# Two heads side by side in a prompt-attention stage, with one dense accumulator, and four smaller reorderings

### What is the reference?

```
def rms_norm(x, g): y = x32 * rsqrt(mean(x32*x32) + EPS); return y * g
layer A: u, v, gate = split(rms_norm(h) @ w_in_a); s = mix(layer_norm(v)); h += (u * s * silu(gate)) @ w_out_a
embed:   h += (p[i] @ w_ple[i]) * sigmoid(rms_norm(h) @ w_gate[i])
k, v   = split(rms_norm(h) @ w_kv)
layer B: q, gate = split(rms_norm(h) @ w_in_b)
         z = q k^T * scale + bias;  mask = k_pos < q_pos
         log_1mb = where(mask, log_sigmoid(-z), 0); after = suffix sum of log_1mb over keys
         w = where(mask, exp(log_sigmoid(z) + after), 0);  h += ((w v) * silu(gate)) @ w_out_b
embed again, final rms_norm
```

### What does the change do?

The edits, by place:

- Start. DVE takes `bn_stats` of the loaded rows of x (mean square = variance + mean squared, a value for each token), ACT and DVE make the root on five columns, DVE writes it on a diagonal, and TensorE spreads it to all partitions with a ones matrix after the first dense panel. ACT, not DVE, copies x to `h`. The transposes of the spatial weights move behind the first four value panels.
- Gains. For all panels but those of keys, values, queries and gates of attention, POOL no longer multiplies the gain into the weights; ACT and DVE multiply it into `act_hi` and `act_lo` while they split. `w_hi` then waits for the load itself.
- Attention. A round is now one key block for both heads, four rounds for a pair. Logits of the two heads stand next to each other on TensorE (rows 0 to 63 and 64 to 127 of the array), likewise the values (columns 0 to 63 and 64 to 127). Logits are issued a round ahead, in a ring of four banks: `zb[0]`, `zb[1]` and the two banks of `acc[1]`. So `acc[0]` is the only dense accumulator, and `take_dense` waits until the panel before is evacuated. The prompt's transposed keys and values go through their own bank; those of the sampled rows are done for all pairs at once in the last `pair_step`.
- Sample stage. values(b-1) is loaded after keys(b), each as soon as its own buffer is free. SP waits with the store of the sampled keys, ahead of the first cache loads, until they are transposed.

```diff
 # start, DVE
-            for c in range(TT):
-                t = turn()
-                dve.tensor_copy(h[...], t[...]).then_inc(acc_read, 1)
+            for c in range(TT):
+                dve.wait_ge(x_in[c], 16)
+                for c2 in range(2):
+                    ins = dve.bn_stats(bst[0:n, c, c2, :], x_nat[0:n, c, c2 * 512:(c2 + 1) * 512])
...
+            dve.wait_ge(x_root, 2)
+            newton(ln_s[:, 1, :], ln_s[:, 0, :], ln_s[:, 2, :])
+            for c in range(TT):
+                ins = dve.tensor_scalar(diag[0:n, c, 0:n], ident[0:n, 0:n], ln_s[0:n, 1, c:c + 1], None, ALU.mult)
+            for n in range(KT):
+                lo_x(n, 0, None, g_norm_c[0])
...
+            dve.wait_ge(rinv_full, 1)
+            dve.tensor_copy(rinv[:, 0:TP], zb[0][:, 0:TP])
 # ACT, a panel's rounding and the activations' split
-                act.wait_ge(raw_scaled, panel.now(1))
+                if scaled(panel.before + panel.here):
+                    act.wait_ge(raw_scaled, panel.now(1 - END_PL0))
+                else:
+                    act.wait_ge(raw_in[s], panel.lap(SLOTS) * 16 + 16)
+                    nc.scalar.activation(act_hi[into][:, sl(n), :], h[:, sl(n), :], ACT.Identity,
+                                         scale=gain[:, sl(n)]).then_inc(x_hi, 1)
 # TensorE, attention
+        z_ring = [zb, [acc[1][:, 0, :], acc[1][:, 1, :]]]
+        o_bank, turn_bank = ob
+            def take_dense():
+                pe.wait_ge(acc_read, accs.now(2))
+                accs.step()
+                return acc[0]
+            def logits(j, par):
+                for e in range(2):
+                    if not (blk.reg is None and blk.now() < 4):
+                        pe.wait_ge(exp_done, blk.now(-3))
+                    blk.step()
+                for e in range(2):
+                    r = slice(e * DH, (e + 1) * DH)
+                    pe.matmul(z_ring[j % 2][e][:, 0:w], kt_t[r, par, kb * P:(kb + 1) * P], qt_t[r, par, kb * P:TP], ...)
+                for e in range(2):
+                    pe.matmul(z_ring[j % 2][e][:, 0:P], ident_b[:, :], unseen[:, :], ...).then_inc(z_full, 1)
+            def values(j, par):
+                for e in range(2):
+                    r = slice(e * DH, (e + 1) * DH)
+                    mm = pe.matmul(o_bank[r, kb * P:TP], vb_nat[:, par, kb, r], wts[:, e, 0:w], ...)
+            def pair_step(par, dense, att, prev, first=False):
+                for j in range(QB):
+                    if dense:
+                        pe.wait_ge(lo_made, panel.now(1))
+                        t = take_dense()
+                        products(t, s, act_hi[1], act_lo[1], range(0, KT // 2), True, False, split)
+                    if att and j < QB - 1:
+                        logits(j + 1, 1 - par)
+                    if dense and j == QB - 1:
+                        logits(0, par)
+                    if dense:
+                        products(t, s, act_hi[1], act_lo[1], range(KT // 2, KT), False, True, ...).then_inc(panel_done, 1)
+                    if att and j > 0:
+                        values(j - 1, 1 - par)
+                    if prev and j == 0:
+                        values(QB - 1, par)
+                    if dense and j == 1:
+                        turn_prompt(kt_t[:, par, :])
+                    if dense and j == 2:
+                        turn_prompt(vt_t[:, :])
+                    if att:
+                        after(j, 1 - par)
+                    if not dense and j < 2:
+                        turn_sample((kts, vts)[j])
+                if not dense:
+                    values(QB - 1, 1 - par)
 # DVE, a round
+                for j in range(QB):
+                    if att and j < QB - 1:
+                        relu_z(j + 1, i - 1)
+                    if dense and j == QB - 1:
+                        relu_z(0, i)
+                    if dense:
+                        evacuate(j, i, par, att)
+                    if dense and j == QB - 1:
+                        softplus(0, par)
+                    if att and j < QB - 1:
+                        softplus(j + 1, 1 - par)
+                    if dense:
+                        split_next()
+                    if prev and j == 0:
+                        out_gated(par)
+                    if prev and j == 1:
+                        out_low(i - 2)
...
+                    if not dense and j < 2:
+                        turned_sample((ks_nat, vs_nat)[j])
 # ACT, a round
+                    if att and j < QB - 1:
+                        logs(j + 1, i - 1)
+                    if dense and j == QB - 1:
+                        logs(0, i)
+                    if dense:
+                        split_next()
+                    if att:
+                        weights(j, i - 1)
+                    if j == 0 and prev:
+                        out_hi(i - 2)
 # SP, sample stage
+            sp.wait_ge(acc_read, ACC_S + 2)
+            sp.dma_start(k_sample.rearrange("b q h d -> (b q) (h d)"), ks_nat[:, :]).then_inc(ks_out, 16)
...
-            for b in range(2, NB):
-                sp.wait_ge(keyed, (b - 1) * KEYS)
-                load_keys(b)
-                sp.wait_ge(v_full, (b - 1) * 2)
-                load_values(b)
+            for b in range(2, NB + 1):
+                if b < NB:
+                    sp.wait_ge(keyed, (b - 1) * KEYS)
+                    load_keys(b)
+                if b > 2:
+                    sp.wait_ge(v_full, (b - 2) * 2)
+                    load_values(b - 1)
```

More of the change, by code:

```diff
@@ L770, in embed @@
                 squares(KT - 1, True)
-            embed()
+            panel.step(END_PL0)
+            embed(0)
             turns[0] = NP - 1
@@ L1009, in pair_step @@
                         opair.step()
                         out_hi(i - 2)
-                if att and not dense:
-                    weights(2 * QB - 1, i - 1)
-                    opair.step()
-                    out_hi(i - 1)
                 if dense:
-                    accs.step(6)
+                    accs.step(4)
                     act.wait_ge(acc_read, accs.now(2))
@@ L1288, in _ @@
             wblk, opair = Count(), Count()
-            def logits(n, par):
-                e, kb = n // QB, QB - 1 - n % QB
-                w = (QB - kb) * P
-                if not (blk.reg is None and blk.now() < 2):
-                    pe.wait_ge(exp_done, blk.now(-1))
-                r = slice(e * DH, (e + 1) * DH)
-                pe.matmul(zb[n % 2][:, 0:w], kt_t[r, par, kb * P:(kb + 1) * P], qt_t[r, par, kb * P:TP],
-                          start=True, stop=False, skip_group_check=True)
-                pe.matmul(zb[n % 2][:, 0:P], ident_b[:, :], unseen[:, :], start=False, stop=False,
-                          skip_group_check=True).then_inc(z_full, 1)
-                blk.step()
@@ L1348, in pair_step @@
-                        if n % 2 == 1:
-                            mm.then_inc(panel_done, 1)
-                            panel.step()
-                    if att and n < 2 * QB - 1 and (n > 0 or prev):
-                        logits(n + 1, 1 - par)
-                    if att and (n > 0 or prev):
-                        values((n - 1) % (2 * QB), 1 - par if n > 0 else par)
-                    if att and n == 0 and not prev:
-                        logits(1, 1 - par)
-                    if dense and n == 3:
-                        turn_tokens(kt_t[:, par, :])
@@ L1360, in pair_step @@
[L1360 to L1364 removed]
+                        pe.wait_ge(lo_made, panel.now(1))
+                        t = take_dense()
+                        split = KT * 4 if first and j == 0 else None
+                        products(t, s, act_hi[1], act_lo[1], range(0, KT // 2), True, False, split)
+                    if att and j < QB - 1:
+                        logits(j + 1, 1 - par)
@@ L1649, in _ @@
                 ins.then_inc(stats_done, 1)
+            value_tiles(0)
+            for half in range(2):
+                t = turn()
+                dve.tensor_copy(ws_t[:, half * (NG // 2):(half + 1) * (NG // 2), :], t[:, 0, :]).then_inc(acc_read, 1)
+            with repeat(dve, N_AV // SLOTS - 1, (panel, SLOTS), (done, SLOTS), (accs, 2 * SLOTS), (turns, SLOTS)) as i:
+                value_tiles(i + 1)
             dve.wait_ge(stats_done, N_AV // SLOTS)
```

482 lines of the change are left out of this document (246 added, 236 removed).

### Where does the old version spend its time?

How to read it: one execution, slowest core, us unless ns; L and a number is a source line. 1 busy time by engine, 2 the same in 40 slices (tenths; PEclk the granted TensorE clock), 3 DMA queues, 4 the chain that set the end, 5 groups by cost and what they waited for, 6 DMA issues and landing times.

```text
span 1241.9 us, 20511 instructions
## 1 busy us (share of the span) xinstructions
PE 1150.2 (93%) x7950; PEld 1007.1 (81%) x7950; DVE 608.0 (49%) x869; ACT 438.4 (35%) x685; POOL 358.1 (29%) x262
## 2 busy tenths in 40 slices
PE   7899799999999897998999999999988868799797
PEld 6899699999999897997877778787646546489796
DVE  5655445533455444555666666665443212233443
ACT  5111235431343323233455546545533212122321
POOL 6422166522365146462111111100001000005542
PEclk9999899999999998999999999999957877779899
DMA  8222122233222422213122121121315564712201
GB/s 228 83 68 84 51 69 68 85 97 94 72 68 68 120 85 68 68 52 87 51 69 69 51 66 53 51 68 34 115 46 203 176 231 172 242 53 79 68 1 72
DMA packets 148264, 111.23 MB, mean 90 GB/s; under 512 B 3970, under 2 KB 138258, under 8 KB 148114
## 3 DMA queue, kind: packets, MB, share of 16 engines
q1 hardware_dynamic: 148210, 110.49, 28.9%
HBM read 103.53 MB, written 6.95 MB: 89 GB/s over the span
## 4 chain that ended last, share of the span: by engine, by line
PE 79%; DVE 6%; SPq 4%; DMA 3%; POOL 3%; issue 2%; ACT 2%; DVEq 0%; ACTq 0%; POOLq 0%
PE acc L1127 54%; PE zb L1296 4%; PE ob L1327 4%; DMA kpage<-in_cache_k_dram 3%; PE acc L1390 2%; PE zb L1312 2%; PE zb L1315 2%; PE acc L1280 2%; SPq L558 2%; PE zb L1250 1%; PE ob L1439 1%; POOL sumsq L704 1%; POOL raw L669 1%; PE acc L1161 1%; PE zb L1299 1%
## 5 line engine op out<-in xcount | busy, mean ns | idle before, releaser
L1127 PE MATMUL acc<-act_hi,w_hi 128*128 128x272 f32 x1904 | 403.5, 293 | 17.6 <-DVE gate L1744 9.1
L1127 PE MATMUL acc<-act_hi,w_lo 128*128 128x272 f32 x1904 | 398.2, 291 | 0.0
L1127 PE MATMUL acc<-act_lo,w_hi 128*128 128x272 f32 x1904 | 397.8, 291 | 0.0
L1127 PEld LDWEIGHTS acc<-act_hi,w_hi 128*128 128x128 f32 x1904 | 304.7, 191 | 24.0 <-issue 10.2
L1127 PEld LDWEIGHTS acc<-act_lo,w_hi 128*128 128x128 f32 x1904 | 304.1, 192 | 0.0
L1127 PEld LDWEIGHTS acc<-act_hi,w_lo 128*128 128x128 f32 x1904 | 302.6, 192 | 0.0
L669 POOL TENSOR_TENSOR raw<-raw,cols 128x1024 f32<-128x1024 f32 x96 | 194.0, 2031 | 295.4 <-DMA raw<-in_w_in_b_dram 114.9
L838 ACT ACTIVATE w_hi<-raw 128x1024 fp32r<-128x1024 f32 x120 | 126.4, 1055 | 224.3 <-PE acc L1127 143.9
L1537 DVE TENSOR_TENSOR w_lo<-raw,w_hi 128x1024 fp32r<-128x1024 f32 x120 | 168.6, 1406 | 68.5 <-ACT w_hi L838 68.0
L1767 DVE TENSOR_SCALAR relz<-zb,bias 128x128 f32<-128x128 f32 (+1 forms) x64 | 35.2, 550 | 97.1 <-ACT absz L983 97.1
L983 ACT ACTIVATE absz<-zb,bias 128x128 f32<-128x128 f32 (+1 forms) x64 | 33.7, 526 | 121.4 <-PE zb L1299 121.3
(11 more groups left out here) (234 smaller groups left out, 1322.3 us busy)
## 6 DMA issues: line engine op xcount, KB each, us to landing
raw<-in_w_in_a_dram SPq DMA_DIRECT2D x48, 512.0 KB, 4.0
kpage<-in_cache_k_dram SPq DMA_DIRECT2D x32, 512.0 KB, 5.8
vpage<-in_cache_v_dram SPq DMA_DIRECT2D x32, 512.0 KB, 5.1
raw<-in_w_out_a_dram SPq DMA_DIRECT2D x16, 512.0 KB, 4.0
raw<-in_w_ple_gate_dram SPq DMA_DIRECT2D x16, 512.0 KB, 3.9
raw<-in_w_kv_dram SPq DMA_DIRECT2D x16, 512.0 KB, 3.9
raw<-in_w_in_b_dram SPq DMA_DIRECT2D x16, 512.0 KB, 4.0
raw<-in_w_out_b_dram SPq DMA_DIRECT2D x8, 512.0 KB, 5.6
```

The costliest lines, as they stand in the source:

```text
L1127: mm = pe.matmul(t[:, c, 0:TH], wt[:, s, kt, :], xt[:, kt, c * TH:(c + 1) * TH], start=start and kt == kts[0] and wt is w_hi and xt is xh, ...
```

### What were the times without the change?

| | us |
|---|---|
| median of 3 runs (1242.97 to 1245.74) | 1244.79 |
| the profiled execution | 1243.67 |
| its span, first to last instruction | 1241.9 |
| TensorE busy in it | 1150.2 (93%) |
| VectorE, ScalarE, GpSimd busy | 608.0, 438.4, 358.1 |
| mean granted TensorE clock | 0.931 |
| chain that ended last, on TensorE | 79% |

### What was predicted before the run?

TensorE's matmuls were taken to bound a steady pair; last pair, sample steps and embedding stages to be waits. Terms 7.5 + 7.2 - 7.4 + 39.1 + 12.7 + 35.5 + 7.2 = 101.8 off 1243.7 gave 1142 us, range 1120 to 1180.

### Did it help?

Faster: a run takes 8.6% less time than it did.

The changed kernel takes 1137.94 us in the median of 4 runs (1136.23 to 1138.23), the kernel before 1243.88 beside it (1242.04 to 1245.74): a ratio of 0.9145, with a 95% interval of [0.9128, 0.9163]. 1142 was forecast. The profiled execution took 1136.23, its span is 1133.7 us, the mean granted clock 0.965 for 0.931.

The account below looks back on a forecast made before the run.

Parts of the forecast that it names:

- Part 1: Steady attention pair: both heads' logits, and both heads' values, run fully side by side; 38.4 us for 44.7 before slips.
- rival A: Steady pairs: heads overlap only in part, or row tiles not at all; each pair about 2.8 us dearer, 1162; chance 0.14.
- B: Steady pairs: the two heads do not overlap at all; 40 us more, 1182 in all; chance 0.08.
- Part 2: Steady pairs, single accumulator and logits a round ahead: evacuation stays covered; a pair 39.0 us, seven pairs gain 39.1.
- the 0.6 for slips: Steady pair: allowance of 0.6 us added, giving a pair of 39.0 us.
- Rival C: Steady pairs: VectorE becomes the bound at about 42.5 us a pair; 25 more, 1167 in all; chance 0.09.
- rival D: Dense panels beside attention: VectorE evacuates the single accumulator only after softplus; 4.4 us a panel, 1266 in all; chance 0.03.
- Part 3: First pair's dense panels: each waits for the evacuation before it, the first evacuation for 1/rms; loss 7.4 us.
- Part 4: Last pair, without dense work: four rounds instead of eight take 32 us for 44.7, first cache load just hidden; gain 12.7.
- Part 5: Sample stage: values loads queued behind the next keys end TensorE's page wait; 13.6 us a step, gain 35.5.
- Part 6: Before both embedding stages: GpSimd's weight scaling leaves the chain of squares and root; gain 7.2 us, twice.
- Part 7: Start: 1/rms from bn_stats lets the third dense panel start earlier, less 1.5 us for spatial transposes; gain 7.5 us.

### Why was the prediction right?

- **Part 1.** Right. By the shares of the chain, logits are 3.0 us, values 2.8, masks 0.9, transposes 1.2 and dense 24.5 a pair, each within 0.4 of what was taken. The two steps apart cost 3.35 and 3.4, so rivals A and B fall. The order of starts and ends that the Trainium skill (TensorE: Matmul & The Clock Gate, section Part 3: Packing small matmuls — row/col tiling) states gave rival A by the reading that head two begins behind a record of head one. The 1.06 us for four records disagree with that reading, for row tiles as the 1.01 do for column tiles.
- **Part 2.** Right in kind, off by 1.05 a pair: 37.95 instead of 39.0, which over seven pairs is 7.4 of the 7.7 us between 46.8 and 39.1. Nearly all of that lies in two terms. The sums measure 5.8 and not 6.5: I had kept their time, but they now follow values four times a pair instead of eight, and the first sums behind values cost 0.2 more. The Trainium skill (TensorEngine Tiling (Array Packing), section Key Properties) says that a change of tiling mode drains the engine; the 0.60 for 0.40 agree with it. And the 0.6 for slips was not needed: TensorE has no wait in the six steady pairs, and 1.5 us in the pair ahead of them. Rival C falls with VectorE's 26.8 us; rival D would have come true with another order on VectorE, at a third of its price.
- **Part 3.** Right: -6.0 for -7.4, by the single accumulator, as the run with two accumulators shows. TensorE's wait for kt_t, which the prediction named as a sign of being wrong, is this one, 6.7 us in the first pair. The working did not see that GpSimd's scaling makes 1/rms there longer: its three steps take 5.97 us in the kernel before and 4.69 in the changed one, for 2.11 without the scaling.
- **Part 4.** The size was right by luck, 12.5 for 12.7, for the event that ends the stretch was the other one: the first cache load came 2.6 us after the last values. The forecast was 28.6 for the load and 32 for the values; the keys started at 32.1, and the values were through at 29.5. The working counted with half clock, and the granted clock was 0.88 until the values ended. What the new rounds by themselves gain here no run takes apart.
- **Part 5.** Right: 36.6 for 35.5; the old order alone gives 37.5 back.
- **Part 6.** Right: 8.4 (7.0 when the changed kernel was profiled again) and 7.0 for 7.2 each; scaling by ones takes the first back. The second was not tried.
- **Part 7.** The step that failed. The gain was there, 8.7 by the fourth panel, but the spatial transposes that I put at 1.5 us cost 5.9. I had counted TensorE's part and not the place of the copies in VectorE's queue, behind 3.06 us of statistics: 3.0 are the wait for the copies, and 1.6 more that panel five, behind the wait, takes 7.6 us for 6.0; the rest is TensorE's part. With the copies ahead of the statistics the lead at panel 64 is 8.8.

The start was 4.8 too high and the pairs 7.7 too low; the other terms came within 1.4 each. These two errors have opposite signs and cancel in part, so that the sum of 101.8 for 108.2 is closer than its terms deserve: that is luck.

### What carries over to other kernels?

In this kernel, products that leave half of the array's rows or columns idle run two at a time when they are issued side by side, and each change between kinds of product that is saved counts too, with 0.2 us where it was measured. A single accumulator costs nothing here where there is other work between panels and the evacuation stands first in its engine's queue; where there is none, as in the first pair, it costs 10 us. An edit's price lies where it stands in every queue: the three places where a copy, a store or an accumulator stood in the wrong place were worth 18 us by themselves, a sixth of the whole change.

### What did the runs show of the hardware?

- VectorE's steps with two 544-column fp32 inputs in SBUF take 0.73 us alone and 2.31 beside GpSimd's multiplications. In the changed kernel the last scaling ends at 548.62, and the step that starts behind it, at 549.23, takes 0.74 again. The Trainium skill (SBUF — State Buffer, section SBUF: two separate sides) has such a step and a GpSimd instruction exclude each other for their whole length; 2.31 for 0.73 agrees: a step can have waited for one scaling of 1.87, or a part of it.
- The dense panel behind TensorE's wait of 6.7 us in the first pair takes 8.41 us at a granted clock of 0.72, where one that follows another takes 6.02 at 1.00, and the first keys behind a wait for pages 3.67 at 0.50, for 1.92 at 1.00. Each of these waits costs some 2 us more than its length. Behind the wait of 2.53 us in the embedding stage the price was nothing in one execution of the changed kernel and 1.5 us in another.
- The end of the first panel, which hangs on the first loads, lies between 24.2 and 26.4 us in executions of kernels that are alike up to there. Ends of stretches are compared by what they gain, not by their place.
